# Early sums of the output projection for 13 of 16 half tiles, five of them placed between the products of the transpose phase and the Gram loop

## The edit

The left halves' early sums of tiles 0 to 4 are no longer in the block. Their 30 products are single instructions between others: one half tile's six after the transposes of tiles 4 to 9, the next one's six around the prefix products, and 18 at two places of each turn of the Gram loop (`between`). The block keeps the left halves of tiles 5 to 7 and gains the right halves of tiles 0 to 4: 8 half tiles as before. The left weights are loaded at the stage's start, the right ones where the left ones were loaded. The loop's decay spans use one accumulator bank where they used two. Some zero fills move behind the loop. In the fourth stage the right halves of tiles 0 to 4 start from a stored sum too, one product by the identity where there were six, and the half tiles are taken in another order.

```diff
+        early_w = ([at(kb, 512) for kb in (201, 203, 205, 190.5, 127, 129)],
+                   [at(kb, 512) for kb in (155, 157, 159, 161, 149, 163)])
+        EARLY1 = 5
+        EARLY = [(t, 0) for t in range(NT)] + [(t, 1) for t in range(EARLY1)]
+        NE0 = 5
+        NEK = len(EARLY_K)
-        EARLY_BANK = (0, 1, 6, 7, 0, 1, 6, 7)
+        EARLY_BANK = (6, 7, 7, 7, 7, 0, 1, 6, 7, 0, 1, 6, 7)
...
         # third stage, SyncE
+            for w, k in zip(early_w[0], EARLY_K):
+                sp.dma_start(w, w_out[0, k * P:(k + 1) * P, 0:512]).then_inc(s3_ew0, 16)
             sp.dma_start(m_pre, cst[:, M_PRE * P:(M_PRE + 2) * P].rearrange("p (a n) -> p a n", a=2)).then_inc(s3_cst, 16)
...
         # third stage, ScalarE
+            early_sums(0)
+            early_sums(1)
             transposed(0)
             decayed(0)
...
             for t in range(1, TA):
                 transposed(t)
                 decayed(t)
+                if t % 3 == 0:
+                    early_sums(1 + t // 3)
...
-            for w, k in zip(early_w, EARLY_K):
-                act.dma_start(w, w_out[0, k * P:(k + 1) * P, 0:512]).then_inc(s3_ew, 16)
+            for w, k in zip(early_w[1], EARLY_K):
+                act.dma_start(w, w_out[0, k * P:(k + 1) * P, 512:1024]).then_inc(s3_ew1, 16)
...
         # third stage, TensorE
+            def early_part(e, i0, i1):
+                t, hh = EARLY[e]
+                if i0 == 0:
+                    if e == 0:
+                        pe.wait_ge(s3_ew0, 16 * NEK)
+                    if 2 <= e <= NE0:
+                        pe.wait_ge(s3_ey, e)
+                    if e == NT:
+                        pe.wait_ge(s3_ew1, 16 * NEK)
+                    if e >= NE0 + 4:
+                        pe.wait_ge(s3_ey, e - 3)
+                for i in range(i0, i1):
+                    last = nc.tensor.matmul(psum[:, EARLY_BANK[e], :], early_mix[i][:, t * P:(t + 1) * P], early_w[hh][i],
+                                            start=i == 0, stop=i == NEK - 1)
+                if i1 == NEK:
+                    last.then_inc(s3_ep, 1)
...
                 last.then_inc(s3_tr, 1)
+                if t >= 4:
+                    early_part(0, t - 4, t - 3)
+            early_part(1, 0, 2)
             pe.wait_ge(s3_g, 1)
...
             last.then_inc(s3_pre, 1)
+            early_part(1, 2, NEK)
+
+            def between(n):
+                if n < 3 * NEK:
+                    early_part(2 + n // NEK, n % NEK, n % NEK + 1)
...
                         nc.tensor.transpose(psum[:, 0, i * P:(i + 1) * P], v, ident)
+                if t:
+                    between(2 * t - 2)
                 pe.wait_ge(s3_kb, t + 1)
...
                 pe.wait_ge(s3_gU, t + 1)
-                if t >= 2:
-                    pe.wait_ge(s3_E, t - 1)
-                nc.tensor.matmul(psum[:, 6 + t % 2, :], m_same, ...
+                if t:
+                    pe.wait_ge(s3_E, t)
+                else:
+                    pe.wait_ge(s3_ey, 1)
+                nc.tensor.matmul(psum[:, 6, :], m_same, ...
...
                 gram(t)
                 if t + 2 < TA:
                     spans(t + 2)
-
-            pe.wait_ge(s3_ew, 16 * len(EARLY_K))
+                between(2 * t + 1)
+
             pe.wait_ge(s3_kqv, TA)
             pe.wait_ge(s3_E, TA)
-            for t in range(NT):
...
+            for e in range(NE0, len(EARLY)):
+                early_part(e, 0, NEK)
...
         # fourth stage
-        ORDER4 = [(t, 1) for t in range(4)] + [(t, 0) for t in range(4)] + [(t, hh) for t in range(4, NT) for hh in range(2)]
+        ORDER4 = [(t, 1) for t in range(EARLY1, NT)] + [(t, 1) for t in range(EARLY1)] + [(t, 0) for t in range(NT)]
...
             sp.wait_ge(s4_S, 2 * STEPS)
+            sp.dma_start(early_in[1], early_dram[1, 0:EARLY1 * P].rearrange("(t p) n -> p t n", p=P)).then_inc(s4_early1, 16)
             sp.dma_start(gate1, drow(gate_dram[0:1, :])).then_inc(s4_g1, 16)
             sp.dma_start(xr, x.rearrange("a (t p) n -> p (a t) n", p=P)).then_inc(s4_x, 16)
...
-                if hh:
+                if hh and t >= EARLY1:
                     project(n, early_k)
                 else:
-                    nc.tensor.matmul(psum[:, 4 + n % 4, :], ident, early_in[:, t], start=True, stop=False)
+                    if hh:
+                        pe.wait_ge(s4_early1, 16)
+                    else:
+                        pe.wait_ge(s4_early0, 16)
+                    nc.tensor.matmul(psum[:, 4 + n % 4, :], ident, early_in[hh][:, t], start=True, stop=False)
```

More of the change, by code:

```diff
@@ L1208, in trunk, with early_y, early_rows_of @@
         early_mix = [convT[:, 0], convT[:, 1]] + [attnT[:, k] for k in range(4)]
-        early_w = [at(kb, 512) for kb in (155, 157, 159, 161, 149, 163)]
-        early_y = at(167, 512), at(133, 512)
-        EARLY_BANK = (0, 1, 6, 7, 0, 1, 6, 7)
-        early_dram = nc.dram_tensor("early_out", (L, 512), F32).ap()
+        early_w = ([at(kb, 512) for kb in (201, 203, 205, 190.5, 127, 129)],
[5 more added lines that the diff above has]
+        EARLY_BANK = (6, 7, 7, 7, 7, 0, 1, 6, 7, 0, 1, 6, 7)
+        early_dram = nc.dram_tensor("early_out", (2, L, 512), F32).ap()
+        def early_y(e):
+            return at(123 + 2 * (e % 2), 512) if e < NE0 else at((167, 133)[e % 2], 512)
+        def early_rows_of(e):
+            t, hh = EARLY[e]
+            return early_dram[hh, t * P:(t + 1) * P, :]
         third = ExitStack()
@@ L1229, in trunk @@
         s3_R32, s3_T0, s3_T1 = sems("R32 T0 T1")
-        s3_ew, s3_ep, s3_ey = sems("ew ep ey")
-        s3_est = [sem("s3_est0"), sem("s3_est1")]
+        s3_ew0, s3_ew1, s3_ep, s3_ey = sems("ew0 ew1 ep ey")
+        s3_esp, s3_est = ([sem(f"s3_{n}{i}") for i in range(2)] for n in ("esp", "est"))
         s3_kvb, s3_qg, s3_qgt, s3_w, s3_u, s3_wv, s3_uv, s3_qgv = sems("kvb qg qgt w u wv uv qgv")
@@ L1313, in spread, with early_stored @@
                     inverse_in(sp, g, 1)
+            def early_stored(e):
+                sp.wait_ge(s3_ey, e + 1)
+                sp.dma_start(early_rows_of(e), early_y(e)).then_inc(s3_esp[e % 2], 16)
+            early_stored(0)
+            early_stored(1)
             for t in range(TA):
                 sp.wait_ge(s3_L, t + 1)
+                if t == 3 or t == 6:
+                    early_stored(1 + t // 3)
                 sp.dma_start(low_dram[t], Ln_all[:, t].rearrange("p a n -> p (a n)")).then_inc(s3_low[t % 2], 16)
@@ L1322, in _ @@
                 if t == LAST_TILE[0]:
+                    early_stored(4)
                     spread(0)
@@ L1325, in _ @@
             spread(1)
+            sp.wait_ge(s3_esp[0], 48)
+            sp.wait_ge(s3_esp[1], 32)
         @b3.gpsimd
@@ L1369, in _ @@
                     nc.gpsimd.memset(sysXT[1], 0.0).then_inc(s3_one, 1)
-                elif t <= 5:
+                elif t <= 3:
                     nc.gpsimd.memset(X_all[:, 2 * t - 2:2 * t], 0.0).then_inc(s3_clear, 1)
@@ L1398, in products, with early_rows @@
                                             egam[:, t].unsqueeze(3).broadcast_to([P, 2, NH, HD]), ALU.mult).then_inc(s3_qg, 1)
[L1400 to L1405, removed]
+            def early_rows(e):
+                pool.wait_ge(s3_ey, e + 1)
+                nc.gpsimd.dma_start(early_rows_of(e), early_y(e)).then_inc(s3_est[e % 2], 16)
+            pool.wait_ge(s3_esp[0], 48)
+            pool.wait_ge(s3_esp[1], 32)
+            nc.gpsimd.memset(X_all[:, 6:8], 0.0).then_inc(s3_clear, 1)
+            early_rows(NE0)
+            early_rows(NE0 + 1)
             pool.wait_ge(s3_L, TA)
@@ L1409, in _ @@
             offdiagonal(1)
-            for t in range(2, NT):
-                early_rows(t)
+            early_rows(NE0 + 2)
+            pool.wait_ge(s3_ep, NT)
+            nc.gpsimd.memset(X_all[:, 8:10], 0.0).then_inc(s3_clear, 1)
+            for e in range(NE0 + 3, len(EARLY)):
+                early_rows(e)
             for t in range(TA):
@@ L1415, in _ @@
                     offdiagonal(t + 2)
-            pool.wait_ge(s3_est[0], 16 * (NT // 2))
-            pool.wait_ge(s3_est[1], 16 * (NT // 2))
+            pool.wait_ge(s3_est[0], 16 * 4)
+            pool.wait_ge(s3_est[1], 16 * 4)
         @b3.scalar
@@ L1466, in decayed, with early_sums @@
                 nc.scalar.activation(decay[:, t % 2], decay[:, t % 2], ACT.Exp, scale=-1.0).then_inc(s3_D, 1)
+            def early_sums(e):
+                act.wait_ge(s3_ep, e + 1)
+                j = e if e < NE0 else e - NE0
+                if j >= 2:
+                    act.wait_ge((s3_esp if e < NE0 else s3_est)[e % 2], 16 * (j // 2))
+                nc.scalar.activation(early_y(e), psum[:, EARLY_BANK[e], :], ACT.Copy).then_inc(s3_ey, 1)
+            early_sums(0)
+            early_sums(1)
             transposed(0)
@@ L1487, in _ @@
             act.wait_ge(s3_L, TA - 1)
-            for w, k in zip(early_w, EARLY_K):
```

(43 more changed lines are left out.)

## The program it belongs to

```python
conv_out_l = conformer_conv(gv_l, gg_l, *conv_args)                        # 256 columns
...
o_gdn_l, o_gdn_c = gdn_bidirectional(feats_c, feats_l, with_ctx_out)
gdn_out_l = gdn_output(o_gdn_l, z_l, gdn_norm_g, x.dtype)                  # 256 columns
attn_l, attn_c = gqa_attention(q_l, k_l, v_l, ...)                         # 512 columns
x = x + g1_l * (jnp.concatenate([conv_out_l, gdn_out_l, attn_l], axis=-1) @ w_out)   # 1024 x 1024
...
h2_l = (rms_norm(x, norm2_g) * (1 + sc2_l) + sh2_l).reshape(B * L, D)
y = hierarchical_moe(h2_l, *moe_args)
return x + g2_l * y.reshape(B, L, D), None
```

## Where the time went without the edit

| stretch of the trace, us | what runs there | PE busy | DVE busy | POOL busy | granted clock | DMA share |
|---|---|---|---|---|---|---|
| 636 to 657 | token transposes, prefix sums | 11.97 | 13.66 | 10.63 | 0.74 | 0.07 |
| 657 to 704 | Gram loop, 10 tiles | 33.37 | 41.84 | 39.62 | 0.94 | 0.23 |
| 704 to 757 | block of early sums | 43.82 | 17.34 | 8.12 | 0.90 | 0.76 |
| 757 to 847 | inverse and its products | 76.80 | 61.80 | 39.46 | 0.98 | 0.08 |
| 847 to 960 | scan, first part of the projection | 110.08 | 75.28 | 48.80 | 0.92 | 0.27 |
| 960 to 1050 | rest of the projection, routing | 57.94 | 51.53 | 2.17 | 0.76 | 0.35 |
| 1050 to 1623 | experts, final sum and norm | 486.72 | 93.00 | 41.67 | 0.93 | 0.95 |

### Its profile

One profiled execution on the slowest core, in us unless ns is written; L12 is line 12 of the kernel. 1 busy time (PEld: TensorE's weight loads), 2 busy tenths in 40 slices (PEclk: granted clock), 3 DMA queues, 4 the chain that ended last, 5 costly groups with the idle time before them and its releaser, 6 DMA issues. The chain is left out here.

```text
span 1623.2 us, 23414 instructions
## 1 busy us (share of the span) xinstructions
PE 1398.3 (86%) x9492; PEld 738.1 (45%) x9492; DVE 718.0 (44%) x1085; ACT 373.7 (23%) x742; POOL 399.2 (25%) x437
## 2 busy tenths in 40 slices
PE   5899999998999897669979997369799999986993
PEld 3334557465454453435879644223244334322341
DVE  3168675754556654871947654701011111100115
ACT  5101102123444444612532122011011101100103
POOL 0100002342656765742548200000000000000005
PEclk9899999999999998889988999579999999988997
DMA  9734200005950000128012403599999999999948
GB/s 356 272 130 156 91 0 0 1 1 190 349 193 1 0 1 10 40 85 101 11 34 81 170 1 113 247 420 427 427 426 414 420 428 426 428 427 427 423 181 315
DMA packets 110127, 333.75 MB, mean 206 GB/s; under 512 B 41756, under 2 KB 74811, under 8 KB 94658
## 3 DMA queue, kind: packets, MB, share of 16 engines
q1 hardware_dynamic: 91124, 297.14, 46.9%
q0 software_dynamic: 5968, 21.50, 3.4%
q10 hardware_dynamic: 12928, 13.63, 2.8%
HBM read 277.98 MB, written 54.27 MB: 205 GB/s over the span
## 5 line engine op out<-in xcount | busy, mean ns | idle before, releaser
L2781 PE MATMUL psum<-arena 128*32 128x512 f32 (+2 forms) x2448 | 437.5, 618 | 46.3 <-DMA arena<-in_expert_w_up 19.0
L2781 PEld LDWEIGHTS psum<-arena 128*32 128x32 f32 (+2 forms) x2448 | 150.5, 129 | 303.8 <-issue 300.2
L963 POOL TENSOR_TENSOR arena<-arena 128x512 f32<-128x512 f32 x112 | 145.3, 1319 | 89.5 <-DVE arena L981 66.1
L868 PE MATMUL psum<-arena 128*128 128x512 f32 (+1 forms) x416 | 166.5, 557 | 0.0
L2711 DVE TENSOR_TENSOR arena<-arena,psum 128x512 f32<-128x512 f32 x20 | 13.8, 688 | 311.1 <-PE psum L2781 311.1
L2615 POOL DMA_INDIRECT arena<-normed_rows,arena x21 | 19.8, 945 | 503.5 <-PE psum L2771 446.4
L415 DVE TENSOR_REDUCE q_hl<-psum 128x1 fp32r<-128x1280 f32 x64 | 94.6, 1478 | 72.2 <-PE psum L407 72.2
L868 PEld LDWEIGHTS psum<-arena 128*128 128x128 f32 x416 | 79.0, 193 | 87.1 <-issue 79.4
L1030 ACT ACTIVATE arena<-psum 128x512 f32<-128x512 f32 x160 | 86.7, 598 | 78.6 <-PE psum L1077 78.5
L875 PE MATMUL psum<-arena 128*128 128x512 f32 (+1 forms) x256 | 85.4, 489 | 0.0
L2722 DVE SCALAR_TENSOR_TENSOR small<-psum,small,arena 128x512 f32<-128x512 f32 x40 | 28.2, 747 | 124.7 <-PE psum L2781 124.7
(11 more groups left out here) (403 smaller groups left out, 1866.5 us busy)
## 6 DMA issues: line engine op xcount, KB each, us to landing
arena<-in_expert_w_gate SPq DMA_DIRECT2D x32, 2048.0 KB, 29.5
arena<-in_expert_w_up SPq DMA_DIRECT2D x32, 2048.0 KB, 25.9
arena<-in_expert_w_down SPq DMA_DIRECT2D x32, 2048.0 KB, 27.9
expert_out<-small SPq DMA_DIRECT2D x1, 28672.0 KB, 87.1
arena<-in_mod_w SPq DMA_DIRECT2D x24, 1024.0 KB, 5.5
expert_out<-small ACTq DMA_DIRECT2D x20, 512.0 KB, 10.2
arena<-in_w_in SPq DMA_DIRECT2D x2, 3072.0 KB, 11.7
arena<-in_x SPq DMA_DIRECT2D x8, 512.0 KB, 14.0
```

Of the source, the lines that this page charges most:

```text
L868: last = nc.tensor.matmul(b[:, 0:nt], w[:, k, i * P:(i + 1) * P], hT[:, k, t0:t0 + nt], **flags)
L963: nc.gpsimd.tensor_tensor(acc[:, p % 2, b], acc[:, p % 2, b], pT[:, order2(p, j, b) % 8], ALU.add).then_inc(s2_add, 1)
L2781: last = nc.tensor.matmul(psum[c:c + m, bank, :], lhs[:, k, c:c + m], w.rearrange("p (k f) -> p k f", k=n)[:, k, cols], start=k == 0, stop ...
```

## A guess before measuring

TensorE was taken to set the pace in the fourth stage; 17 + 4 - 1 - 4 gave a gain of about 16 us, so 1611 us, range 1604 to 1619, with chances 0.94 faster, 0.04 the same, 0.02 slower.

## On the chip

Faster: a run takes 0.95% less time than it did.

The changed kernel took 1612.86 us, the median of 4 runs (1606.57 to 1614.67), beside 1627.07 us for the kernel before: a ratio of 0.9905 (95% interval 0.9889 to 0.992). Timed once more on another occasion it took 1606.69 us (1602.55 to 1612.81) beside 1626.15, a ratio of 0.989 (0.9857 to 0.9922). Over both occasions the runs of the kernel before lie between 1620.19 and 1630.59 us, those of the changed kernel between 1602.55 and 1614.67. The profiled execution took 1606.57 us, with a span of 1604.7 us, 18.5 us less than the span before, so its sums are those of a short execution.

A forecast was written before the change was run, and what follows sets the result against it.

The forecast's parts named there:

- 20 products straight off the path, 17 us: Fourth stage: four right half tiles begin with one product by the identity instead of six, taking 20 products, 17 us, off.
- Five products under the normalisation, 4 us: Fourth stage: sums made while VectorE normalises shrink from 24 products to 19; most of these five count, 4 us.
- The 1 us set aside for the input rows: Fourth stage: input rows load behind 1.3 MB of stored sums and may take back 1 us.
- The third stage, 4 us later: Third stage: with 30 products gained and the block keeping 48, it ends some 4 us later, from 0 to 9.
- a start 4 to 7 us later: Gram loop's start: six products among the transposes and two before the prefix products hold it up 4 to 7 us.
- a loop 0 to 5 us longer: Gram loop: gaps of 0.56 and 0.69 us cannot hold 0.90 us products; up to 0.5 us a turn, 0 to 5 in all.
- 5 us of slack: Before the inverse: substitution blocks pass DRAM twice; substitution ended at 729.1, inverse started at 756.81, slack put at about 5 us.
- The four products behind the prefix products: Before the Gram loop: the next four inserted products fit in TensorE's 4.12 us of idle.
- each overflow of a gap of TensorE: Gram loop turns: products of 0.90 us each exceed gaps of 0.56 and 0.69 us, adding up to 0.5 us a turn.
- The block's 43.43 us: Third stage's block: it keeps its 48 products, which took 43.43 us, 0.90 us each.
- The strongest way to a slower kernel: Third stage: all 30 inserted products lengthen it in full, 27 us against 21, giving about 1633 us; slower has chance 0.02.

## Looking back

### Why the prediction was right, point by point

**The main cause.** The prediction put the kernel at 1611 us, a gain of 16; it took 1612.86, and 1606.69 when timed again. The gain is TensorE's work taken off the fourth stage: 25 products, 20 behind the normalisation of the scan's output and 5 under it. With the change's third stage and the fourth stage of before, the kernel took 1629.59 us beside 1626.15 before the change; with both new stages 1606.69. So by the times the fourth stage is worth 22.9 us and the third stage costs 3.6; by the profiles of the two kernels it is 21.4 and 3.5, or 18.0 together, and their spans differ by 18.5. That the first median came within 2 us of the forecast is partly luck, since the two medians lie 6 us apart.

**20 products straight off the path, 17 us.** Right. From the first product behind the normalisation to the end of the last the stage took 55.2 us before (931.91 to 987.1) and 38.0 after (931.65 to 969.7): 17.2 us. TensorE was busy all that time, and the half tiles with a stored sum follow each other every 2.57 us.

**Five products under the normalisation, 4 us.** Right, and for the stated reason. The stretch from the end of the scan to the same point went from 23.43 to 19.14 us: TensorE, not VectorE, ended it, since its row of 24 products had no wait behind it. The 1 us set aside for the input rows, which now load behind 1.3 MB of stored sums, was not needed.

**The third stage, 4 us later.** The size was right: counted from the stage's first transpose the scan ends at 274.4 us, 270.9 before. But that was luck, for the loss does not lie where it was put. The terms given (a start 4 to 7 us later, a loop 0 to 5 us longer, 5 us of slack) add up to about 3 us, from -1 to 7, and not to the stated 4, from 0 to 9. They reach to the first inverse product, and that came only 0.3 us later than before, and up to 1.7 us earlier in three other profiles of the same code. Behind it the changed kernel lost 3.2 us on the way to the scan's end, which the prediction had no term for. With 25 of the 30 inserted products left out, and a wait of 8.69 us for the inverse blocks, the scan still ended at 273.5 us, so most of that loss is there without the products. The slow stretch behind the wait is 2.3 us of it in the changed kernel; the rest is open.

- The loop's start was put 4 to 7 us later; it is 7.3 later. Part of it is a wait of 2.18 us for the early weights, and the first products cost up to 1.9 us each at the low clock. The four products behind the prefix products were to fit in the idle time of TensorE; they held the loop's first transposes 1.4 us beyond it.
- The loop was put 0 to 5 us longer. It is 2.5 us shorter, 44.7 us instead of 47.2. The step that failed was to add each overflow of a gap of TensorE to the turn. VectorE sets the turn, 4.6 to 4.8 us in both kernels after the first ones, and in those turns it shows no wait for TensorE; only in the last does it wait, 1.30 us (0.60 before). Of the 2.5 us, 1.4 is that later start of the first transposes. Most of the other 1.1 is gained at the loop's entry, where TensorE was granted a clock of 1.00, the 2.4 GHz level: VectorE's third normalisation follows its first after 7.05 us instead of 7.99. What the products in the loop cost also hangs on what stands ahead of the loop. Left out (15 of the 18), they gave back 0.3 us behind the busy start, the loop taking 44.7 us with them and 44.3 without. Where ten of the first twelve were missing they cost 3.5 us, 50.1 with them and 46.6 without: TensorE entered at the low clock, the first inserted product lasting 1.92 us instead of 1.02, and VectorE waited for it. That the clock alone makes this difference is not shown.
- The block's 43.43 us were kept in the sum. It took 41.4 us, as it no longer starts behind an idle TensorE: its first 6 us are at a granted clock of 1.00, and were at 0.70.
- The slack of 5 us between the inverse blocks' arrival and the end of the block was a guess, and a fair one. In the six profiles of the new third stage, whole or with products left out, in which TensorE waits for the blocks, the first inverse product comes 24.6 to 24.9 us after the substitution ends. By that, an estimate for the kernel before is 753.8 us, 3 ahead of its first inverse product at 756.81. (Its transfers were issued over 12.45 us, not 10.16, so the true slack may be smaller.) The substitution ended 3.3 us later by the stage's time, not 4.8 as the loop did, so the slack hid all but 0.3 us of it.
- What was not foreseen is that the wait has a price behind it. TensorE had waited 6.41 us, and the stretch to the third tile's products took 24.25 us at a granted clock of 0.83; it was 21.94 at 1.00. The Trainium skill, on the page "TensorE: Matmul & The Clock Gate", section "What's actually happening", says that an idle TensorE falls to half its clock; this trace agrees, with a granted clock of 0.50 right behind the wait and 1.97 us for the first 32 inverse products instead of 1.15. Filling the wait with six useless products brought them back to 1.15 us, but the stretch only to 23.75: ScalarE, held by the store of an early sum for some 5 us, came late with its evictions, TensorE waited 2.29 us for it, and its next 128 products were at 0.71 again.

**The strongest way to a slower kernel** was that all 30 inserted products lengthen the third stage in full, by 27 us. The loop's end moved by 4.8 us, the scan's end by 3.5, and the kernel with the new third stage alone took 3.6 us more than before. Most of the 30 products fitted where TensorE had stood idle: before the loop, in its turns, and in the 9.18 us that the block had waited for weights.

**What stays open.** Runs of the changed kernel spread from 1602.55 to 1614.67 us, and the profiled ones were 1606.57 and 1605.52. Where the longer ones spend their time no profile shows. Nor is it known why the same code starts its loop 25.4 to 26.9 us into the stage and has its first inverse product at 117.6 to 119.5. Behind the inverse's first tiles the way to the scan's end took 129.7 us before and 130.3 to 132.2 in four profiles of the new stage, so the last 1 us of the third stage's loss is not assigned. And the kernel before has one profile, against which all of this is counted.

### What to carry to other kernels

Work that a saturated stage can do without its last input belongs in an earlier stage that another engine paces: 25 products here were worth 21 us late, and the early stage ended 3 to 4 us later. Before adding work to a loop, find the engine that paces it, and look at the clock of the engine that gets the work as it enters: the same 15 products cost 0.3 us behind a busy TensorE and 3.5 behind an idle one. When an engine is freed from a wait, look for the transfer that it will now wait for, and for what it does at the low clock behind that.

### What the runs showed of the hardware

A VectorE operation on two operands in SBUF was held by GpSimd. The normalisation of a tile takes 0.68 or 0.69 us the first three times and 1.75 to 1.77 us in every later turn, in both kernels; the timeline of VectorE and that of GpSimd, kernel before:

```profile
664.37 0.68 DVE L1613 TENSOR_TENSOR arena<-arena,small 128x512 f32<-128x512 f32 x1
...
678.54 1.76 DVE L1613 TENSOR_TENSOR arena<-arena,small 128x512 f32<-128x512 f32 x1
```

```profile
678.02 1.73 POOL L1357 TENSOR_TENSOR arena<-arena 128x512 f32<-128x512 f32 x1
```

The long one ends 0.55 us after GpSimd's instruction does. The Trainium skill, on the page "SBUF — State Buffer", section "Who interferes with whom", says that such an instruction contends with a GpSimd instruction that reads SBUF; this trace agrees. So it was VectorE and GpSimd together that left TensorE the room for 18 products in the loop, and with them that room is used up.
